# Query norm of the third token group: raw tiles copied out of PSUM, the norm finished inside the attention's second unit, banks given by name

### Which function is being tuned?

```python
z = h @ w_in
c_q, c_kv, k_pe, dq, dk, dv, gate_logits = jnp.split(z, _in_split_points(), axis=-1)
q = (rms_norm(c_q, g_q_norm) @ w_uq).reshape(b, s, MLA_HEADS, MLA_NOPE_DIM + MLA_ROPE_DIM)
q_nope = q[..., :MLA_NOPE_DIM]
q_pe = apply_rope(q[..., MLA_NOPE_DIM:], cos_m, sin_m)
kv = (rms_norm(c_kv, g_kv_norm) @ w_ukv).reshape(b, s, MLA_HEADS, MLA_NOPE_DIM + MLA_V_DIM)
...
dq = apply_rope(dq.reshape(b, s, DIFF_HEADS * 2, DIFF_HEAD_DIM), cos_d, sin_d)
o = diff_attention(dq, dk, dv, lam)
```

### What was edited?

The compressed-query tiles and their row sums take their banks from two tables instead of from the rotation: the tiles 4, 5, 6, 7; 0, 2, 3, 4; 5, 7, 1, 5, the row sums 1, 6, 7. The four tiles of group 2 are copied by ScalarE, unscaled, into new tiles `cq_raw` behind their squares. A bank of group 2 counts as empty after this copy. TensorE issues the scores of unit 0 ahead of the third row sum, and those of unit 1 behind it. ScalarE takes the third group's root behind the exponentials of units 0 and 1. VectorE scales the third group, out of `cq_raw`, at the end of unit 1. `n4_rstd` of group 1 stays in buffer 0. `cq_raw[0]` lies in the second `qp` tile, which waits for it. GpSimd issues `uq` 0 behind tile (0, 2) and `ukv` 0 behind tile (2, 1); its three memsets now stand ahead of the load of `ukv` 1.

```diff
+CQ_BANKS = [(4, 5, 6, 7), (0, 2, 3, 4), (5, 7, 1, 5)]
+N4_BANKS = [1, 6, 7]
...
+            def n4_sum(g):
+
+                n = QA[g][1]
+                b = claim(N4_BANKS[g])
+                for kc in range(4):
+                    pw.wait_ge(ACT.sem, ACT.at("n4", "sq", g, kc))
...
-                    b = bank_of["cq", g, cc] = turn_of(every)
+                    b = claim(CQ_BANKS[g][cc])
...
-                    emptied[b] = (DVE, ("cqn", g, cc))
...
+                    emptied[b] = (DVE, ("cqn", g, cc)) if g < 2 else (ACT, ("cq_raw", cc))
+                    if g and cc == 0:
+                        n4_sum(g - 1)
...
             s_unit(0)
+            n4_sum(2)
             s_unit(1)
...
+                    if g == 2:
+                        if cc:
+                            aw.wait_ge(MM.sem, MM.at("n4", "sum", 1))
+                        act.activation(out=cq_raw[cc], in_=ps[:, CQ_BANKS[g][cc], 0:n],
+                                       func=AF.Copy).then_inc(ACT.sem, ACT.up("cq_raw", cc))
+                    if g and cc == 0:
+                        n4_root(g - 1)
...
+                if u == 0:
+                    n4_root(2)
...
+            n4_weigh(0)
+            cq_norm(0)
+            n4_weigh(1)
+            cq_norm(1)
+            n4_weigh(2)
...
+                    if r == R_QP:
+                        after("cqn", 2, 3)
...
+                if u == 1:
+                    cq_norm(2)
...
                 if name == ("uq", 0):
+                    ow.wait_ge(MM.sem, MM.at("cq", 0, 2))
+                if name == ("ukv", 0):
+                    ow.wait_ge(MM.sem, MM.at("cq", 2, 1))
+                if name == ("ukv", 1):
                     ow.wait_ge(MM.sem, MM.at("cq", 2, 3))
```

More of the change, by code:

```diff
@@ L274, in _program @@
     cqn = at(B + 127744, "cqn", [128, 4, Q], BF16)
+    cq_raw0 = at(B + 203840, "cq_raw0", [128, 1, 257], F32)
+    cq_raw1 = at(B + 142912, "cq_raw1", [128, 3, 257], F32)
+    cq_raw = [cq_raw0[:, 0, :], *(cq_raw1[:, i, :] for i in range(3))]
     qpt = at(B + 136000, "qpt", [128, 2, 384], F32)
@@ L503, in _ @@
                     roped(R_DQ + h * 3 + g, ("dq", h // 2), h % 2 * 128, 128, c0, n, lambda kc, c0, n: hA[:, kc, c0:c0 + n])
+            def n4_sum(g):
[3 more added lines that the diff above has]
+                    pw.wait_ge(ACT.sem, ACT.at("n4", "sq", g, kc))
+                    m = pe.matmul(ps[:, b, 0:n], lhsT=ones[:, :], rhs=n4_sq[:, g % 2, kc, 0:n], start=kc == 0, stop=kc == 3)
+                m.then_inc(MM.sem, MM.up("n4", "sum", g))
+                emptied[b] = (DVE, ("n4", "w", g))
             for g, (c0, n) in enumerate(QA):
@@ L512, in _ @@
                     m.then_inc(MM.sem, MM.up("cq", g, cc))
-                    emptied[b] = (DVE, ("cqn", g, cc))
-                    if g and cc == 0 or g == 2 and cc == 3:
-                        gi = g if cc else g - 1
-                        ni = QA[gi][1]
-                        b = bank_of["n4", gi] = turn_of(every)
-                        for kc in range(4):
-                            pw.wait_ge(ACT.sem, ACT.at("n4", "sq", gi, kc))
-                            m = pe.matmul(ps[:, b, 0:ni], lhsT=ones[:, :], rhs=n4_sq[:, gi % 2, kc, 0:ni], start=kc == 0,
-                                          stop=kc == 3)
-                        m.then_inc(MM.sem, MM.up("n4", "sum", gi))
-                        emptied[b] = (DVE, ("n4", "w", gi))
+                    emptied[b] = (DVE, ("cqn", g, cc)) if g < 2 else (ACT, ("cq_raw", cc))
+                    if g and cc == 0:
+                        n4_sum(g - 1)
             fill_turn = [0]
@@ L974, in lnexp, with n4_root @@
                 act.activation(out=out, in_=out, func=AF.Exp, scale=-0.5).then_inc(ACT.sem, ACT.up(nm, "rstd", g))
+            def n4_root(g):
+                w = n4_rstd[:, g // 2, 0:QA[g][1]]
+                aw.wait_ge(DVE.sem, DVE.at("n4", "w2", g))
+                act.activation(out=w, in_=w, func=AF.Ln, bias=ccol(CS_EPS1),
+                               scale=float(1.0 / 512)).then_inc(ACT.sem, ACT.up("n4", "ln", g))
+                aw.wait_ge(ACT.sem, ACT.at("n4", "ln", g))
+                act.activation(out=w, in_=w, func=AF.Exp, scale=-0.5).then_inc(ACT.sem, ACT.up("n4", "rstd", g))
             aw.wait_ge(DVE.sem, DVE.at("rope", R_DQ + 23))
@@ L981, in _ @@
                         aw.wait_ge(MM.sem, MM.at("n4", "sum", 0))
-                    act.activation(out=n4_sq[:, g % 2, cc, 0:n], in_=ps[:, bank_of["cq", g, cc], 0:n],
+                    act.activation(out=n4_sq[:, g % 2, cc, 0:n], in_=ps[:, CQ_BANKS[g][cc], 0:n],
                                    func=AF.Square).then_inc(ACT.sem, ACT.up("n4", "sq", g, cc))
-                    if g and cc == 0 or g == 2 and cc == 3:
-                        gi = g if cc else g - 1
-                        w = n4_rstd[:, gi % 2, 0:QA[gi][1]]
-                        aw.wait_ge(DVE.sem, DVE.at("n4", "w2", gi))
-                        act.activation(out=w, in_=w, func=AF.Ln, bias=ccol(CS_EPS1),
-                                       scale=float(1.0 / 512)).then_inc(ACT.sem, ACT.up("n4", "ln", gi))
-                        aw.wait_ge(ACT.sem, ACT.at("n4", "ln", gi))
-                        act.activation(out=w, in_=w, func=AF.Exp, scale=-0.5).then_inc(ACT.sem, ACT.up("n4", "rstd", gi))
+                    if g == 2:
[5 more added lines that the diff above has]
+                        n4_root(g - 1)
             def exp_unit(u):
```

22 lines of the change are left out of this document (14 added, 8 removed).

### What does the profiler show before the change?

The page is one execution under the profiler, slowest core; times in us unless marked ns, Lnnn a source line. Parts: engine busy times, 40 slices in busy tenths (PEclk is TensorE's granted clock), DMA queues, the critical chain, the costliest instruction groups (busy, mean ns, idle before and its releaser), DMA issues.

```text
span 2435.6 us, 45363 instructions; the slowest of 8 cores (2431.8 to 2435.6 us)
## 1 busy us (share of the span) xinstructions
PE 2371.5 (97%) x17989; PEld 1582.3 (65%) x18040; DVE 1223.4 (50%) x2137; ACT 991.5 (41%) x1453; POOL 141.8 (6%) x235
## 2 busy tenths in 40 slices
PE   6999998999999999999999999999999999999997
PEld 2444465777777777666666666666666666666665
DVE  5745574445444443353333335763466356536655
ACT  3525674787878875121112347220122022102233
POOL 1000020000000000000000000000000000000002
PEclk9999999999999999999999999999999999999999
DMA  9513212000001003465557531444444344454443
GB/s 241 139 33 57 48 36 46 10 8 10 8 14 28 4 6 54 87 113 90 115 109 160 101 53 27 79 78 79 70 77 85 67 77 74 84 94 77 73 80 139
DMA packets 39373, 172.17 MB, mean 71 GB/s; under 512 B 3840, under 2 KB 10880, under 8 KB 30976
## 3 DMA queue, kind: packets, MB, share of 16 engines
q0 software_dynamic: 30240, 138.49, 32.9%
q1 hardware_dynamic: 8928, 30.78, 3.8%
HBM read 293.05 MB, written 8.39 MB: 124 GB/s over the span
## 4 chain that ended last, share of the span: by engine, by line
PE 94%; DMA 2%; ACT 1%; DVE 1%; issue 1%; POOL 0%; DVEq 0%; ACTq 0%; POOLq 0%
PE ps L817 25%; PE ps L829 13%; PE ps L695 9%; PE ps L489 7%; PE ps L637 7%; PE ps L714 5%; PE ps L702 5%; PE ps L450 4%; PE ps L610 4%; PE ps L618 2%; PE ps L620 2%; PE ps L420 2%; DMA xst<-xkv 2%; PE ps L582 1%; PE ps L726 1%; PE ps L757 1%
## 5 line engine op out<-in xcount | busy, mean ns | idle before, releaser
L817 PE MATMUL ps<-h,wslg 128*128 128x342 bf16 (+1 forms) x4224 | 615.8, 308 | 0.0
L817 PEld LDWEIGHTS ps<-h,wslg 128*128 128x128 bf16 x4224 | 409.8, 97 | 205.0
L999 ACT ACTIVATE pT<-ps 128x768 bf16<-128x768 f32 (+1 forms) x576 | 419.7, 741 | 98.4 <-PE ps L610 42.1
L1121 ACT ACTIVATE cbuf<-ubuf,cst 128x1025 f32<-128x1025 f32 x88 | 109.3, 1242 | 550.5 <-DVE ubuf L1153 550.5
L829 PE MATMUL ps<-aT,wslg 128*128 128x342 bf16 (+3 forms) x1848 | 270.0, 308 | 0.0
L829 PEld LDWEIGHTS ps<-aT,wslg 128*128 128x128 bf16 x1848 | 179.1, 97 | 89.7
L695 PE MATMUL ps<-hA,wslg 128*128 128x342 bf16 (+1 forms) x1440 | 224.2, 308 | 0.0
L637 PE MATMUL ps<-dv,pT 128*128 128x129 bf16 (+1 forms) x2304 | 195.2, 220 | 1.6
L695 PEld LDWEIGHTS ps<-hA,wslg 128*128 128x128 bf16 x1440 | 139.6, 97 | 69.4
L610 PE MATMUL ps<-dqm,dk 128*128 128x384 bf16 (+1 forms) x768 | 175.4, 310 | 8.4 <-DVE cqn L1332 3.8
L637 PEld LDWEIGHTS ps<-dv,pT 128*128 128x128 bf16 (+1 forms) x2304 | 161.7, 105 | 31.8 <-issue 3.1
(11 more groups left out here) (240 smaller groups left out, 2746.1 us busy)
## 6 DMA issues: line engine op xcount, KB each, us to landing
wslg<-wflat POOLq DMA_DIRECT2D x103, 512.0 KB, 5.5
wslg<-wflat POOLq DMA_DIRECT2D x23, 1024.0 KB, 12.7
wslg<-wflat POOLq DMA_DIRECT2D x28, 704.0 KB, 7.2
wsl<-wflat POOLq DMA_DIRECT2D x11, 1024.0 KB, 10.3
xst<-xkv SPq DMA_DIRECT2D x10, 1024.0 KB, 6.6
xst<-xkv POOLq DMA_DIRECT2D x6, 1024.0 KB, 27.9
xa<-xq SPq DMA_DIRECT2D x2, 2050.0 KB, 17.7
xb<-xq SPq DMA_DIRECT2D x2, 2050.0 KB, 15.9
```

The costliest lines, as they stand in the source:

```text
L817: m = pe.matmul(ps[:, b, 0:n], lhsT=wv[:, kc, :], rhs=h3[:, kc, c0:c0 + n], start=kc == 0, stop=kc == KC - 1)
L999: act.activation(out=pT[:, u % 4, :, 0:n], in_=ps[:, u % 2 * 2:u % 2 * 2 + 2, 0:n], func=AF.Exp, scale=float(64.0 ** -0.5 if kind == "d" e ...
```

### What were the times without the change?

| what | value |
|---|---|
| median of 3 runs | 2438.29 us (2437.87 to 2739.06) |
| profiled execution, its own time | 2437.27 us |
| its span (first to last instruction, slowest core) | 2435.6 us |
| spans of the cores | 2431.8 to 2435.6 us |
| busy: TensorE, VectorE, ScalarE, GpSimd | 2371.5, 1223.4, 991.5, 141.8 us |
| granted TensorE clock, mean of the profiled core | 0.995 |

### What did the forecast say?

TensorE was taken to bound the kernel (chain 94% matmuls). From 2437.27 profiled, minus 8.5 for first stop and hand-over, plus 0.9 bank wait, gives 2429.7; forecast 2430.0, own range 2426 to 2432, full range 2425 to 2434.5.

### What happened to the run time?

Run time stayed within half a per cent, down by 0.17%.

The changed kernel took 2434.02 us (median; lowest 2430.89), the kernel before on the same chips 2438.07 (2436.60). The ratio is 0.9983, with a 95% interval of 0.9976 to 0.9990: 4 us of gain, 2 to 6 by the interval, where 8 were forecast. Medians here are over all timings, ratios leave out those in a slower state of the chip (here 5 of 20 after and 3 of 20 before), and without these the medians are 2432.24 and 2437.95 us. The range 2425.0 to 2434.5 holds the median at its upper end. The profiled execution took 2432.63 us, with a span of 2431.1 on core 4.

What follows compares the result with a forecast made beforehand.

Steps and rivals of the forecast that it cites:

- the rival of the clock: First units: three short stops halve the clock anyway, 3.1 us lost, time 2432.8; chance 0.15. Also called "the clock falls anyway".
- The first stop: TensorE's 1.75 us standstill before tile (2, 2) goes as the tile takes bank 1: 1.91 us gained.
- The hand-over: Third row sum to fifth unit's scores: 3.79 us, not 11.10; scores start at T + 4.59 (T: last tile's end).
- the copies: Four new ScalarE copies of group 2's tiles, 0.4 us each; only the fourth stands before the first exponential.
- The bank wait: At the first cross query, the shifted rotation makes TensorE wait 0.91 us for VectorE's add of the last output tile.
- The memsets: Moved behind GpSimd's wait for head 1's weights, they end 4.6 us ahead of the first latent score: no cost.
- The sentence about the Trainium skill: At unit 36, shared SBUF interface could lengthen VectorE's chain by at most 2.4 us, sum 2432.1; rows show no lengthening.
- The prediction's own sign of being wrong: Among the signs of being wrong: a saving at unit 4 that is smaller by the end of the attention.
- The time is that of the slowest core: Core 6 gains 7.4 us and ends at 2427.1, after the profiled core's 2426.4, so 8.5 of 2435.6 are gained.

Runs made afterwards that it cites:

- e7: e3 with the first up-projection load issued behind tile (2, 3): 2435.17 us, 0.9988 of the kernel before.
- e1: Changed kernel with the bank rotation moved on by fifteen behind the query tiles, so later stages use their old banks: 2431.72 us, ratio 0.9971.
- experiment 4: The run e6, more memsets in the same place, with the skill's rule that VectorE and GpSimd share ports, held by whichever starts first: 2432.43 us.
- e3: Changed kernel with the bank rotation put back as before and the three memsets ahead of GpSimd's wait for head 1's weights: 2429.57 us, ratio 0.9963.
- e12: e1 (memsets late) with the difference's three scalar multiplications made one product of two tensors, in every head: 2429.69 us, ratio 0.9955.
- e4: Kernel before with only the bank rotation moved on by one behind the query tiles: 2438.99 us, ratio 1.0001.
- e5: Kernel before with only the three memsets moved to where the changed kernel has them: 2439.02 us, ratio 1.0004.
- e9: Kernel before with only the banks of tiles (2, 2) and (2, 3) exchanged: 2436.60 us, ratio 0.9993.
- e11: e3 with the first up-projection load issued behind tile (2, 2): ratio 0.9981, timings scattered too widely to be used.
- e6: e1 with the two query-tile memsets done twice in the same late place: 2432.43 us.

### Why was the prediction right and wrong?

**The number.** The forecast of 2430.0 lies 4.0 us under 2434.02 (2.2 under 2432.24), and both values lie above its own range, 2426 to 2432. The wide range holds the time because it was stretched to 2434.5 for the rival of the clock, which came true in another place; that is luck and not merit.

**The first stop: right.** 1.91 forecast, 8.17 - 6.26 = 1.91 measured between the row sums, 1.77 of it with the bank alone.

**The hand-over: right, to 0.05 us.** Fifth scores at T + 4.59 forecast, T + 4.55 measured; the copies 0.38 against the 0.4 taken; the third unit's scores came at T + 1.77 in place of T + 1.86, because the first exponential started 0.1 earlier and its two banks came free 0.96 after that. The stop there reads 0.36 and not 0.63, but the forecast counted it from the issue of the matmul before and the trace counts from its end, so only 0.1 of that is a difference. The clock stayed at 1.00 on all cores. e7 shows the counterpart: with a stop of some 3.6 left in the same place, half clock and its 2 us come back. B should have fallen by 5.5 to 7.3; without the memsets' fault it fell by 6.3 on the mean (51.8 to 45.5), and on core 4 from 52.46 to 45.52, 6.9 against 7.3; the 0.35 by which the stop at VectorE's cast grew makes up the difference.

**The bank wait: right.** 0.91 forecast, 0.98 measured, 1.2 in the stretch D. It is undone by one line (e1).

**The memsets: wrong, and this is the step that failed.** "4.6 us ahead of their reader: nothing" looked at whether they end in time for their reader. They do, by 6.5 us (447.17 against the first latent score at 453.63). It then asked if memset and VectorE hold each other up, and answered from rows of the wrong kinds: a product with both inputs in SBUF and the long memset's time a column. The chain at unit 36 begins with four scalar multiplications, and for those said nothing. They ran 1.1 us longer in all, and the way to TensorE has no slack: sum, root, exponential, score. The sentence about the Trainium skill (GPSIMD Engine Reference, its specifications) set a bound of 2.4 us and a sum of 2432.1, and took of the rule only its part on two SBUF inputs, which the trace does not bear out for a memset. By the Trainium skill's rule cited in experiment 4 it was the two-port mode that struck here; the traces show that the scalar multiplications were held, and not in which mode they ran. The prediction chose the rows against that sentence, and the rows were not about the disputed thing. Price: 1.1 us in B on every core (46.6 against 45.5), and the clock falls behind the new stop on top.

**The clock in later places: not in the sum.** Behind the new stop it fell on cores 0, 4 and 5, and cost these 1.1 to 1.7 in C and up to 0.4 in B. In the cross attention it fell on six cores in place of two, 1.6 us each. For core 4, which set the time: A -2.8, B -5.4, C +0.8, D +1.2, E +1.7, which is -4.5, as 2435.6 to 2431.1. Forecast for this core were -9.2 + 0.9 = -8.3. The difference of 3.8 is, in the main, the clock in the cross attention (1.7), the stop at unit 39 (1.1), the half clock behind it (0.4 in B, and C 0.8 above before, 1.1 above e3) and the smaller stops (0.35 at the cast, 0.2 more in D than forecast); A, which fell by 0.9 more than forecast, took some of it back, and this is its scatter. The rival "the clock falls anyway" had the price about right (3) and the place wrong. The prediction's own sign of being wrong, a saving that is smaller by the end of the attention, came true: on core 4 the fifth unit's scores came 10.1 us earlier (420.51 to 410.38), the last latent score 7.4.

**Per core.** "The time is that of the slowest core" was applied to the hand-over alone. Any later place in which some cores lose the clock sets the slowest core too.

**What stays open.** The fall in the cross attention stands behind a stop of 2.46 that all kernels have, and its count among the eight cores was 2 before and 6 after, but also 4, 5, 5, 5, 6, 7, 4, 7, 2, 5, 2 and 3 in e1 to e12. It is 5 in e4, which has the bank wait, and 6 in e5, which hasn't. So these single profiles give no reason to put it down to the change, and none to exclude it. That it costs 1.6 us on a core is measured; that it was chance in this profile is not shown. Also open is why VectorE paused 0.46 us ahead of one reduction. It did so on every core of the changed kernel and of all variants of it but e12, and on none in the kernel before, e4, e5 and e9 (0.10 there), so the memsets and the bank of tile (2, 2) are not the reason.

### What carries over to other kernels?

When work is moved to another engine's quiet time, look up which instructions stand beside it there, by form and not only by engine: a check against rows of another form of instruction is no check. Where a rotation of banks is shortened or lengthened, count it through to the next place that names a bank; such an effect is one line to undo. A short stop may cost its own length or some 1.6 us more by the clock, on some cores and not on others, and the slowest core collects that.

### What did the runs show of the hardware?

A scalar multiplication on VectorE from SBUF to SBUF in float32 that lies beside a memset of GpSimd ends 0.03 to 0.15 us behind the memset, on all eight cores: 0.30 became 0.72 for three columns, 0.28 became up to 1.08 for 128. Products and fused products of two such tensors kept 0.56 and 0.88 beside it. The memset kept 0.95 in all of these.

The first up-projection load, issued behind tile (2, 2) in e11, was waited for between 0.62 and 2.74 us on the eight cores; the granted clock fell behind stops of 2.17 and 2.59 and not behind 2.74 or 1.70. Behind the stop of 2.06 in e6 it fell on six of eight cores, behind that of 1.25 in the changed kernel and in e1 on three, behind that of 1.15 in e5 on none.
